# A three-block transformer kernel on one core: raw residual turned ahead of its norm, token tiles in rotation, heads in other slots, SSM decays on ScalarE

## The chip, the core and the metric

One core of a Trainium2 chip runs the whole program in one launch. The metric is the time of one execution on the device, in microseconds (us); the median of three executions of the kernel before is 2594.85 us (2593.03 to 2595.38). Five engines run side by side, each with its own stream of instructions taken in order: TensorE (PE, the matmuls; PEld is its weight load), VectorE (DVE), ScalarE (ACT), GpSimd (POOL) and SyncE (SP, which here only issues the weight DMAs). They meet at semaphores: an instruction that waits holds back all that stands behind it on its engine.

## The reference, cut to what matters

256 tokens, model width 2048, float32 throughout. First two layers with two kinds of attention each, then a mixer (Mamba-2 SSM beside a dilated-window attention), then a squared-ReLU MLP.

```python
for l in range(2):                                   # first block
    h = rms_norm(x, norm_g[l]); proj = h @ w_in[l]
    q_a, k_a, v_a, z_a, c_q, c_kv, k_r, z_b = split(proj)
    # 8 differential heads: w = softmax(q0 k0 + bias) - lam * softmax(q1 k1 + bias)
    o_a = rms_norm(w @ v_a, subln_g) * (1 - lambda_init) * silu(z_a)
    q_b = rms_norm(c_q, q_norm_g) @ w_uq             # latents: c_q, c_kv
    kv = rms_norm(c_kv, kv_norm_g) @ w_ukv           # k_nope, v_b
    # 8 MLA heads: softmax(q_nope k_nope + rope(q_rope) rope(k_r)) @ v_b
    o_b = (...) * silu(z_b)
    x = x + concat(o_a, o_b) @ w_out[l]
x = rms_norm(x, final_norm_g)

u = rms_norm(x, norm_mix_pre); z, xbc, dt_raw, q, k, v = split(u @ w_in_2)
xbc = silu(causal_conv4(xbc)); xs, bm, cm = split(xbc); dt = softplus(dt_raw + dt_bias)
for g in range(8):                                   # SSM groups of 4 heads, chunks of 128 tokens
    a_cs = cumsum(dt * a)
    decay = exp(where(i >= j, a_cs[i] - a_cs[j], -inf))
    y = ((C B^T) * decay) @ (x dt) + y_from_earlier_chunk + d_skip * x
    y = rms_norm(y * silu(z))                        # per group
y_att = dilated_attention(q, k, v)                   # 16 heads, three dilations mixed
x = x + rms_norm(concat(y, y_att) @ w_out_2, norm_mix_post)
f = relu(rms_norm(x, norm_mlp_pre) @ w_up); out = x + rms_norm((f * f) @ w_down, norm_mlp_post)
```

## The kernel before, in words

Every product with a weight matrix is made of three passes on TensorE: both operands are split into a high part, rounded to the PE's fast 32-bit format, and a low part that is the rest, and hi·hi, hi·lo and lo·hi are added up in PSUM. The weights come in 801 chunks (two rows of 128 by 512 columns, 512 KB for most) through a ring of four buffers. SP loads `raw`, ACT rounds it to `w_hi` (L850), DVE subtracts to get `w_lo` (L1205), PE uses both. A chunk is a **slot** of the schedule: when PE has done chunk j, ACT rounds chunk j+4, DVE splits it, and only then does each engine do the extra work that the tables give it in that slot. So extra work of DVE in a slot starts after a rounding and a split.

The GEMMs run unit by unit (512 output columns). A col unit (L397 to L399) leaves its output with features on partitions and streams 256 tokens per matmul, 24 matmuls a chunk; a row unit (L417 to L419) leaves tokens on partitions and streams 512 columns, 12 a chunk. Per layer: qk (4 col units), va_za (4 row), kr (narrow, for the rope key), c (2 row, the latents), zb (2 row), then with the normed latents uq_rope, nope, vb, and with the heads' outputs o_diff and o_mla. The mixer has qk2 (8 col), v2, z2, dt, conv (8 col), o_att, o_ssm; the MLP 16 up units (col) and 64 short down units (row).

Between GEMMs the input of the next ones has to be turned (features to partitions): `turn` (L451, L453) multiplies tiles by a diagonal matrix that holds the norm's factor, so it comes after the norm; ACT rounds the turned tile (L885), DVE makes the low part (L1240, L1246). Attention heads and SSM groups are hosted in the slots of GEMM units by tables (`DIFF_AT`, `MLA_AT`, `DIL_AT`, `SCAN_AT`): of a differential head score, turning of the probabilities (L464), application to the values (L472 to L474), turning of the output (L481). DVE does the maxima (L1281), the reciprocals and the finish of a head (L1471 for MLA), ACT the exponentials. Before any GEMM a bias table is built by sixteen matmuls (L492, eight heads) and sent through DRAM. In the SSM scan PE broadcasts the cumulated sums (L756), DVE takes differences and the minimum with 0 for each head and block (L1633, twelve a group), ACT takes the exponential of all (L1115), DVE multiplies by the masked C B^T (L1638), PE applies (L768 to L770), DVE adds and gates (L1609, L1615), ACT squares (L890), POOL takes the power, DVE scales (L1619). The convolution's taps read PSUM (L1591, L1600) and so hold the unit's banks.

Of the kernel before, what the change touches and what calls it, by code (L numbers as in the profile page):

```python
# [12 lines left out]
P = 128  # L13
# [36 lines left out]

def unit_order():

    for l in range(DEPTH):
        yield from ((("qk", l, i), UC) for i in range(4))
        yield from ((("va_za", l, i), UC) for i in range(4))
        yield ("kr", l), 2
        yield from ((("c", l, i), UC) for i in range(2))
        yield from ((("zb", l, i), UC) for i in range(2))
        yield ("uq_rope", l), 2
        yield from ((("nope", l, i), 2) for i in range(4))  # L60
# [20 lines left out]
for _key, _n in unit_order():  # L81
    UNITS[_key] = (len(UNITS), N_CHUNKS, _n)
    N_CHUNKS += _n


ACT_KEEPS_OUT = ("kr", "dt", "o_diff", "o_mla", "o_ssm", "down")
OUT_A = dict(zip(UNITS, itertools.accumulate(key[0] not in ACT_KEEPS_OUT for key in UNITS)))
OUT_V = dict(zip(UNITS, itertools.accumulate(key[0] != "up" for key in UNITS)))
KEYS = list(UNITS)


def offsets(*sizes):

    at, out = 0, {}
    for key, n in sizes:
# [9 lines left out]
DIAG = {("x", 0): 1, ("c", 0): 2, ("x", 1): 3, ("c", 1): 4, "pre": 5, "mlp": 6}  # L105

SQUARES = offsets((("x", 0), 1), (("c", 0), 1), (("o", 0), 4), (("c", 1), 1), (("o", 1), 8), ("post", 4),
                  ("mlp", 2 * T), ("end", T))


DIFF_AT = [(0, 3, 4, 7), (3, 7, 8, 11), (7, 11, 12, 14), (11, 14, 15, 17),
           (16, 19, 20, 23), (19, 23, 24, 27), (23, 27, 28, 30), (27, 30, 31, None)]
MLA_AT = [(0, 2, 3, 4), (1, 3, 4, 5), (3, 5, 6, 7), (4, 6, 7, 8),
          (8, 10, 11, 12), (9, 11, 12, 13), (11, 13, 14, 15), (12, 14, 15, 16)]
DIL_AT = [(16 * w + k, 16 * w + min(k + 2, 15), 16 * w + min(k + 3, 15))
          for w in range(2) for k in (0, 2, 4, 6, 8, 10, 11, 13)]

SCAN_AT = [(16 * w + a, 16 * w + b) for w in range(2) for a, b in ((1, 5), (5, 8), (9, 12), (12, 15))]
# [7 lines left out]
def build(nc, x, layer_c, w_in, w_uq, w_ukv, w_out, rel_table, block_c, rows_c, w_in_2,  # L126
          w_out_2, w_up, w_down, c_ident, c_tri, c_mask, c_bucket, c_rope, out):
    with ExitStack() as ctx:
# [11 lines left out]
        a_hi = sb("a_hi", [P, KT, S], F32R)  # L140
        a_lo = sb("a_lo", [P, KT, S], F32R)
        b_hi = sb("b_hi", [P, 8, S], F32R)
        b_lo = sb("b_lo", [P, 8, S], F32R)
# [9 lines left out]
        ARENA = 21 * 1024  # L153
# [13 lines left out]
        def flat(ap):  # L167
            return ap.rearrange("p a s -> p (a s)")

        pg = ctx.enter_context(nc.psum_tensor("pg", [P, 2, 2, 512], F32))  # L170
        pa = ctx.enter_context(nc.psum_tensor("pa", [P, 4, 512], F32))
        bias_dram = nc.dram_tensor("bias_scratch", (P, DH, 512), F32, kind="Internal").ap()


        landed = [sem(f"landed{s}") for s in range(RING)]
        ld_x, ld_table, ld_const, ld_layer, ld_bias = (
            sem(n) for n in ("ld_x", "ld_table", "ld_const", "ld_layer", "ld_bias"))
# [8 lines left out]
        squares, meaned, powered, diagonal = (  # L186
            sem("squares"), sem("meaned"), sem("powered"), sem("diagonal"))

        act_step, dve_step = sem("act_step"), sem("dve_step")
        consts_set, bias_made, bias_act, bias_dve = (  # L190
            sem("consts_set"), sem("bias_made"), sem("bias_act"), sem("bias_dve"))
# [12 lines left out]
        xs_turned, xs_copied, z_gate = sem("xs_turned"), sem("xs_copied"), sem("z_gate")  # L204
        cb_made, rows_made, decayed, scan_exp, masked, scan_x, scan_y, y_made = (
            sem(n) for n in ("cb_made", "rows_made", "decayed", "scan_exp", "masked", "scan_x",
                             "scan_y", "y_made"))
        y_gated, y_squared, scan_out = sem("y_gated"), sem("y_squared"), sem("scan_out")
        hidden_r, hidden = sem("hidden_r"), sem("hidden")
        gained, x_half, gain_free, x_out = sem("gained"), sem("x_half"), sem("gain_free"), sem("x_out")  # L210
# [4 lines left out]
        vec = cut(1024, DH, 512)  # L215
        bias = cut(19456, DH, S)
        diags = cut(18176, 4, P)
# [18 lines left out]
        sq_tmp = cut(12 * 1024, 2 * T, UNIT)  # L236
        gain_row = cut(18 * 1024, D)
# [10 lines left out]
        dA = cut(A + 4 * n2, T, SH)  # L248
        acs = cut(A + 5 * n2, 3, SH)
        aneg = cut(A + 7 * n2, SH)  # L250
        xbc = cut(4 * 1024, 32, S)
        xs = cut(17 * 1024, T, D)
# [8 lines left out]
        h_t = cut(0, 2, 2, UNIT)  # L261
# [5 lines left out]
        r1, r_keep, r2 = stat[:, 40:42], stat[:, 42:44], stat[:, 44:46]  # L267
# [5 lines left out]
        def turn_source(l):  # L273

            return [tok[:, t, 2048 + UNIT * l:2048 + UNIT * (l + 1)] for t in range(T)]

        vecs = bias_dram.rearrange("p h j -> (p h j)")
        skew = bass.AP(tensor=vecs.tensor, offset=vecs.offset + P - 1,
# [1594 lines left out]
```

## Time and profile before

| | us |
|---|---|
| median of three runs | 2594.85 |
| the profiled execution | 2596.44 |
| its span (first to last instruction) | 2594.8 |
| PE busy / DVE / ACT / POOL | 2484.2 / 1469.1 / 1142.8 / 51.2 |
| granted clock, mean | 0.982 |

The execution takes 1.64 us more than its span. Busy time of PE counts a matmul until its modelled end, so neighbours overlap; the spacing of starts is the better measure of what a matmul costs. The stages, by the ends of units on PE: first qk unit ends at 58.3, the four end at 127.4, vb ends at 383.1, o_mla at 499.8; the first qk unit of layer 1 ends at 537.1; o_mla of layer 1 at 978.2, the first qk2 unit at 1019.9; v2 at 1268.3, dt at 1397, conv runs from 1398.1 to 1601.9, o_att and the first o_ssm unit to 1773.3, o_ssm to 1838.6, the first up unit to 1884.9, and the last matmul to 2579.0.

### The profile page before, as it was taken

The page shows a single profiled execution, that of the slowest core. Times are in us where ns is not written, and L with a number is a line of the kernel's source. Part 1 is how long each engine was busy: PE and PEld are TensorE (multiplying, and loading weights), DVE is VectorE, ACT ScalarE, POOL GpSimd, SP SyncE. Part 2 cuts the span into 40 slices and gives each one's busy share as a digit, 9 for nine tenths or more (in the row PEclk, how much of TensorE's full clock was granted, in tenths as well). Part 3 has the DMA queues.
Part 4 walks back from the last instruction along what each step waited for, and adds up shares of the span by engine and source line. Part 5 has one row for each costly group of instructions (what it writes and reads, how often), then busy time and mean ns, then how long its engine had stood idle before and what let it go on. Part 6 is the DMA issues. An engine that isn't in the chain of part 4 may idle for free.

```text
span 2594.8 us, 36945 instructions
## 1 busy us (share of the span) xinstructions
PE 2484.2 (96%) x15360; PEld 2227.2 (86%) x15360; DVE 1469.1 (57%) x2214; ACT 1142.8 (44%) x1638; POOL 51.2 (2%) x75
## 2 busy tenths in 40 slices
PE   8999989999998998999999998999799999999997
PEld 6988878798887888998788998878799999989896
DVE  4446655544566555444455666775555555565555
ACT  3345544434454544334344333344444444444443
POOL 0000000000000000000000000210000000000000
PEclk9999999999999999999999999999899999999998
DMA  6665543456554454666554554335466656666663
GB/s 226 184 192 160 161 143 122 146 172 188 169 164 128 146 170 131 184 183 191 166 146 143 170 156 146 130 130 176 137 187 187 190 180 194 187 190 188 189 187 130
DMA packets 251314, 432.70 MB, mean 167 GB/s; under 512 B 27915, under 2 KB 53003, under 8 KB 250124
## 3 DMA queue, kind: packets, MB, share of 16 engines
q1 hardware_dynamic: 249216, 420.86, 54.2%
q0 software_dynamic: 832, 4.61, 0.5%
q10 hardware_dynamic: 1100, 4.88, 0.5%
q8 instruction: 121, 1.98, 0.3%
q14 instruction: 45, 0.37, 0.0%
HBM read 426.10 MB, written 4.19 MB: 166 GB/s over the span
## 4 chain that ended last, share of the span: by engine, by line
PE 59%; DVE 7%; ACT 2%; issue 1%; POOL 0%; ACTq 0%
PE pg L417 10%; PE pg L419 10%; PE pg L418 10%; PE pg L397 9%; PE pg L399 9%; PE pg L398 9%; DVE w_lo L1205 2%; DVE arena L1600 1%; DVE arena L1633 1%; ACT w_hi L850 1%; PE pa L451 1%; DVE arena L1591 0%; DVE arena L1638 0%; ACT arena L890 0%; ACT arena L1115 0%
## 5 line engine op out<-in xcount | busy, mean ns | idle before, releaser
L1205 DVE TENSOR_TENSOR w_lo<-raw,w_hi 128x1024 fp32r<-128x1024 f32 (+1 forms) x801 | 971.6, 1221 | 914.3 <-ACT w_hi L850 912.7
L850 ACT CAST w_hi<-raw 128x1024 fp32r<-128x1024 f32 (+1 forms) x801 | 830.7, 1044 | 1101.6 <-PE pg L399 536.5
L397 PE MATMUL pg<-a_hi,w_hi 128*128 128x256 f32 x2688 | 765.7, 285 | 8.6 <-DVE w_lo L1205 4.4
L399 PE MATMUL pg<-a_hi,w_lo 128*128 128x256 f32 x2688 | 761.7, 283 | 0.0
L398 PE MATMUL pg<-a_lo,w_hi 128*128 128x256 f32 x2688 | 761.6, 283 | 0.0
L397 PEld LDWEIGHTS pg<-a_hi,w_hi 128*128 128x128 f32 x2688 | 516.8, 192 | 10.8 <-DVE w_lo L1205 5.7
L398 PEld LDWEIGHTS pg<-a_lo,w_hi 128*128 128x128 f32 x2688 | 516.8, 192 | 0.5
L399 PEld LDWEIGHTS pg<-a_hi,w_lo 128*128 128x128 f32 x2688 | 516.6, 192 | 0.0
L417 PE MATMUL pg<-w_hi,a_hi 128*128 128x512 f32 x1200 | 481.5, 401 | 11.2 <-issue 4.2
L419 PE MATMUL pg<-w_hi,a_lo 128*128 128x512 f32 x1200 | 471.0, 392 | 0.0
L418 PE MATMUL pg<-w_lo,a_hi 128*128 128x512 f32 x1200 | 470.4, 392 | 0.0
L417 PEld LDWEIGHTS pg<-w_hi,a_hi 128*128 128x128 f32 x1200 | 227.5, 190 | 62.8 <-issue 9.7
L419 PEld LDWEIGHTS pg<-w_hi,a_lo 128*128 128x128 f32 x1200 | 226.9, 189 | 48.7
L418 PEld LDWEIGHTS pg<-w_lo,a_hi 128*128 128x128 f32 x1200 | 227.7, 190 | 45.0
L417 PE MATMUL pg<-w_hi,b_hi 128*128 128x512 f32 x640 | 255.6, 399 | 6.2 <-issue 6.2
L419 PE MATMUL pg<-w_hi,b_lo 128*128 128x512 f32 x640 | 251.2, 392 | 0.0
L418 PE MATMUL pg<-w_lo,b_hi 128*128 128x512 f32 x640 | 251.2, 392 | 0.0
L417 PEld LDWEIGHTS pg<-w_hi,b_hi 128*128 128x128 f32 x640 | 121.2, 189 | 31.3 <-issue 7.0
L419 PEld LDWEIGHTS pg<-w_hi,b_lo 128*128 128x128 f32 x640 | 121.1, 189 | 25.9
L418 PEld LDWEIGHTS pg<-w_lo,b_hi 128*128 128x128 f32 x640 | 121.2, 189 | 24.3
L899 ACT ACTIVATE arena<-arena,stat 128x128 f32<-128x128 f32 (+1 forms) x128 | 57.0, 446 | 104.0 <-DVE stat L1284 104.0
L1730 POOL TENSOR_TENSOR stat<-stat,minus_half 128x2 f32<-128x2 f32 (+1 forms) x33 | 23.7, 718 | 1769.4 <-DVE stat L1255 1769.4
(203 smaller groups left out, 1495.3 us busy)
## 6 DMA issues: line engine op xcount, KB each, us to landing
raw<-in_w_in SPq DMA_DIRECT2D x384, 512.0 KB
raw<-in_w_out SPq DMA_DIRECT2D x128, 512.0 KB
raw<-in_w_up SPq DMA_DIRECT2D x128, 512.0 KB
raw<-in_w_down SPq DMA_DIRECT2D x128, 512.0 KB
raw<-in_w_ukv SPq DMA_DIRECT2D x32, 256.0 KB
raw<-in_w_uq SPq DMA_DIRECT2D x24, 256.0 KB
arena<-in_rows_c POOLq DMA_DIRECT2D x3, 1024.0 KB, 6.6
xres<-in_x SPq DMA_DIRECT2D x2, 1024.0 KB, 6.9
```

The lines of the kernel that those rows point to most:

```text
L397: pe.matmul(o, wh, ah, start=first, stop=False, skip_group_check=True)
L398: pe.matmul(o, wh, al, start=False, stop=False, skip_group_check=True)
L399: ins = pe.matmul(o, wl, ah, start=False, stop=final, skip_group_check=True)
L417: pe.matmul(o, ah, wh, start=k == 0, stop=False)
L418: pe.matmul(o, ah, wl, start=False, stop=False)
L419: ins = pe.matmul(o, al, wh, start=False, stop=k == chunks * KC - 1)
L451: ins = pe.matmul(o, tile, diags[:, scaled - 1 + t, :], start=True, stop=True)
L850: act.copy(w_hi[:, s, 0:size[c]], raw[:, s, 0:size[c]]).then_inc(rounded, 1)
L899: ins = act.activation(scores[:, mm, a:b], scores[:, mm, a:b], ACT.Exp, bias=neg[:, k:k + 1], accum_out=den[:, k:k + 1])
L1205: dve.tensor_tensor(w_lo[:, s, 0:size[c]], raw[:, s, 0:size[c]], w_hi[:, s, 0:size[c]].bitcast(F32), ALU.subtract).then_inc(split, 1)
L1600: ins = dve.scalar_tensor_tensor(dst, ps[f][:, 0:S - j], bc[:, tap:tap + 1], dst, ALU.mult, ALU.add)
L1633: ins = dve.tensor_scalar(dec[:, r, blk * P:(blk + 1) * P], pa[:, 1 + r // 2, at:at + P], acs[:, blk, h:h + 1], 0.0, ALU.subtract, ALU.min)
```

## The change

It rewrites the schedule in one go. Line numbers here are those of the kernel after.

- **Norm behind the GEMM.** What is turned for qk, qk2 and up is the raw residual (`pe.transpose`, gain applied by ACT and DVE); most of it is turned inside the o_mla units that finish it. The norm's factor is a [128, 256] tile `scales`, made by two matmuls in the first unit (`spread_scales`), and multiplied in when PSUM is emptied. `x` comes in four DMA pieces per token half.
- **Wide units.** qk, qk2 and up (28 of them and the 4 first ones, 2048 triples of matmuls) hold high and low part side by side in one tile `a`, 24 tiles in rotation: a triple becomes a matmul of 512 columns and one of 256, with two weight loads in place of three.
- **Layer order.** c moves right behind qk, kr and zb behind va_za; latents are normed during va_za; DIFF_AT runs over kr, zb, uq_rope, nope and vb, MLA_AT over o_diff and o_mla. `late` keeps a split behind the emptying. The finish of a head on DVE moves from its apply slot to the slot after.
- **Mixer.** Dilated heads from the last v2 unit to the end of z2; conv inputs are copied to SBUF, one tap set per slot; y_att's and the scan's tiles are turned inside units. In the scan the cumulated sums come by DMA (512 KB a group, on POOL's queue) in place of the matmuls, and ACT makes the decays: Relu(a_j - a_i) twelve times (L1334) and Exp of the negative (L1339). DVE's steps of a group spread over three slots.
- **MLP.** The norm's factor of u is taken out of the squared ReLU and put at the end.

```diff
@@ tables
-MLA_AT = [(0, 2, 3, 4), (1, 3, 4, 5), (3, 5, 6, 7), (4, 6, 7, 8),
-          (8, 10, 11, 12), (9, 11, 12, 13), (11, 13, 14, 15), (12, 14, 15, 16)]
+MLA_AT = [(32 + s, 34 + s, 35 + s, 37 + s) for s in (1, 2, 4, 5, 7, 8, 10, 11)]
-SCAN_AT = [(16 * w + a, 16 * w + b) for w in range(2) for a, b in ((1, 5), (5, 8), (9, 12), (12, 15))]
+SCAN_AT = [(5, 8, 11), (8, 11, 14), (12, 15, 18), (16, 19, 22), (19, 22, 28), (23, 26, 29), (27, 30, 33),
+           (30, 33, 36)]
...
@@ PE
+            def wide_unit(key, tiles, hook=no_hook):
...
+                            pe.matmul(bank(key, f), wh, a[:, tiles[k], :, :].rearrange("p i s -> p (i s)"),
+                                      start=k == 0, stop=False, skip_group_check=True)
+                            ins = pe.matmul(bank(key, f)[:, 0:S], wl, a[:, tiles[k], 0, :], start=False,
+                                            stop=k == chunks * KC - 1, skip_group_check=True)
...
+            def spread_scales():
+                for t in range(T):
+                    ins = pe.matmul(pa[:, 0, t * P:(t + 1) * P], ones[:, :], diags[:, t, :], start=True, stop=True)
+                ins.then_inc(scales_made, 1)
...
@@ ACT, scan
-                    if slot == apply_at:
+                    if slot == apply_at + 1:
                         act.wait_ge(y_gated, g + 1)
...
                     if slot == score_at:
-                        act.wait_ge(decayed, g + 1)
-                        act.activation(dec, dec, ACT.Exp).then_inc(scan_exp, 1)
+                        act.wait_ge(rows_in, 16 * (g + 1))
+                        if g:
+                            act.wait_ge(scan_y, g)
+                        for r in range(HPG):
+                            h = g * HPG + r
+                            for blk, t in ((0, 0), (1, 1), (2, 1)):
+                                ins = act.activation(dec[:, r, blk * P:(blk + 1) * P],
+                                                     rows[:, r, t * P:(t + 1) * P], ACT.Relu,
+                                                     bias=acs[:, blk, h:h + 1], scale=-1.0)
+                        ins.then_inc(decayed, 1)
+                        act.wait_ge(decayed, g + 1)
+                        act.activation(dec, dec, ACT.Exp, scale=-1.0).then_inc(scan_exp, 1)
...
@@ DVE, MLA and scan
-                        if slot == apply_at:
+                        if slot == apply_at + 1:
                             dve.wait_ge(applied, g + 1)
...
+                    if slot == score_at + 2:
+                        dve.wait_ge(scan_exp, g + 1)
+                        dve.wait_ge(cb_out, g + 1)
+                        dve.tensor_tensor(dec, dec, c_m.unsqueeze(1).to_broadcast([P, HPG, 3 * P]),
+                                          ALU.mult).then_inc(masked, 1)
```

Two places where the order changes. First DVE among the MLA heads. Before, one slot of it (the kernel before; `arena<-pa,stat,arena` is the finish of a head, `arena,stat<-pa,masks` the maximum of a later one):

```order
L1205 TENSOR_TENSOR w_lo<-raw,w_hi 128x1024 [waits rounded]
L1471 SCALAR_TENSOR_TENSOR arena<-pa,stat,arena 128x128 [waits gate_a,out_turned,applied]
L1471 SCALAR_TENSOR_TENSOR arena<-pa,stat,arena 128x128
L1281 ISA arena,stat<-pa,masks 128x128 [waits p_turned,scored]
L1281 ISA stat 128x1
L1281 ISA arena,stat<-pa,masks 128x256
```

After, one slot of the same stretch:

```order
L1439 TENSOR_TENSOR w_lo<-raw,w_hi 128x1024 [waits rounded]
L1552 TENSOR_TENSOR a<-ps,a 128x256 [waits moved_hi]
L1727 SCALAR_TENSOR_TENSOR arena<-ps,stat,arena 128x128 [waits out_turned,applied]
L1727 SCALAR_TENSOR_TENSOR arena<-ps,stat,arena 128x128
L1548 RECIPROCAL stat<-stat 128x2 [waits exped]
L1439 TENSOR_TENSOR w_lo<-raw,w_hi 128x1024 [waits rounded,dve_step]
```

The rows look alike, but the finish (L1727) now belongs to the head that PE applied one slot earlier, and PE's application in that same slot waits for it, since both heads use one PSUM bank:

```order
L558 MATMUL ps<-arena 128x128 [waits finished,p_copied]
L559 MATMUL ps<-arena 128x128
L560 MATMUL ps<-arena 128x128
L639 MATMUL ps<-arena 128x128 [waits maxed]
L640 MATMUL ps<-arena 128x128
```

That is the application of the second head of a pair, right behind a chunk, and the score of a later one. Second, ACT in the scan, before (L890 is the square of the gated output, L1115 the exponential of the next group):

```order
L850 CAST w_hi<-raw 128x1024 [waits used,landed1]
L890 ACTIVATE arena,stat<-arena 128x256 [waits y_gated]
L890 ACTIVATE arena,stat<-arena 128x256 [waits act_step]
L850 CAST w_hi<-raw 128x1024 [waits used,landed2]
L1115 ACTIVATE arena<-arena 128x1536 [waits decayed]
L850 CAST w_hi<-raw 128x1024 [waits used,landed3]
```

And after:

```order
L987 CAST w_hi<-raw 128x1024 [waits used,landed1]
L1039 ACTIVATE arena,stat<-arena 128x256 [waits y_gated]
L1039 ACTIVATE arena,stat<-arena 128x256 [waits act_step]
L1334 ACTIVATE arena<-arena 128x128 [waits scan_y,rows_in]
L1334 ACTIVATE arena<-arena 128x128 x11
L1339 ACTIVATE arena<-arena 128x1536 [waits decayed]
L987 CAST w_hi<-raw 128x1024 [waits used,landed2]
```

The twelve Relu and the exponential now stand in one slot behind the squares, and in front of the next rounding. On DVE the steps of a group are spread:

```order
L1439 TENSOR_TENSOR w_lo<-raw,w_hi 128x1024 [waits rounded]
L1938 TENSOR_TENSOR arena<-arena,ps 128x512 [waits scan_y,scan_skip]
L1943 TENSOR_TENSOR arena<-arena 128x512 [waits y_made]
L1952 TENSOR_TENSOR arena<-ps,tri 128x128 [waits cb_made]
L1953 COPY arena<-ps 128x128
L1954 TENSOR_TENSOR arena<-ps,tri 128x128
L1439 TENSOR_TENSOR w_lo<-raw,w_hi 128x1024 [waits rounded]
L1502 TENSOR_SCALAR stat<-stat 128x2 [waits y_squared]
L1933 TENSOR_SCALAR arena<-arena,stat 128x256 [waits powered]
L1933 TENSOR_SCALAR arena<-arena,stat 128x256
L1439 TENSOR_TENSOR w_lo<-raw,w_hi 128x1024 [waits rounded]
```

What stood in one slot behind a single split (add and gate, mean, scale) stands now in two, with a further split, which waits for a rounding of ACT, in between.

## Rows read from the trace of the kernel before

**Rows 1.** The page, busy time by engine:

```profile
PE 2484.2 (96%) x15360; PEld 2227.2 (86%) x15360; DVE 1469.1 (57%) x2214; ACT 1142.8 (44%) x1638; POOL 51.2 (2%) x75
```

**Rows 2.** Waits of PE: total us, times, longest:

```profile
PE pa L451 <- DVE arena L1260: 46.2, 6, 13.1
...
PE pa L492 <- DMA arena<-in_rel_table: 6.3, 1, 6.3
...
PE pa L768 <- DVE arena L1638: 2.8, 4, 0.9
```

**Rows 3.** Windows: length, busy PE PEld DVE ACT POOL, clock, DMA share, GB/s:

```profile
0.00:58.30 58.30, 46.02 (x273) 37.02 (x274) 26.02 (x45) 22.80 (x35) 2.57 (x7) 1.00 0.68 233
58.30:127.40 69.10, 69.10 (x578) 69.10 (x577) 31.19 (x27) 26.59 (x27) 0.00 (x0) 1.00 0.65 183
127.40:383.10 255.70, 246.06 (x1278) 206.12 (x1276) 150.26 (x290) 127.50 (x230) 7.20 (x10) 0.99 0.56 162
383.10:499.80 116.70, 111.71 (x537) 93.36 (x536) 61.98 (x119) 51.50 (x94) 0.00 (x0) 0.97 0.44 144
499.80:537.10 37.30, 32.63 (x257) 32.46 (x257) 19.22 (x37) 16.22 (x29) 0.72 (x1) 0.91 0.42 124
978.20:1019.90 41.70, 32.17 (x258) 31.82 (x257) 20.92 (x41) 17.24 (x32) 1.41 (x2) 0.88 0.41 122
1268.30:1398.10 129.80, 123.72 (x643) 104.61 (x642) 66.06 (x168) 57.21 (x119) 0.00 (x0) 0.97 0.48 137
1398.10:1601.90 203.80, 195.44 (x1605) 194.07 (x1605) 134.52 (x213) 83.53 (x91) 0.00 (x0) 0.98 0.53 163
1601.90:1773.30 171.40, 159.97 (x869) 136.70 (x868) 123.67 (x245) 70.06 (x103) 29.49 (x41) 0.97 0.40 129
1773.30:1838.60 65.30, 65.30 (x289) 53.87 (x287) 36.59 (x36) 28.56 (x36) 0.00 (x0) 1.00 0.62 194
1838.60:1884.90 46.30, 33.17 (x258) 33.03 (x258) 25.18 (x41) 20.61 (x36) 1.93 (x3) 0.85 0.38 116
2579.00:2594.80 15.80, 0.10 (x1) 0.00 (x0) 10.56 (x7) 3.90 (x4) 0.71 (x1) 0.57 0.32 133
```

**Rows 4.** Lines by form: count, total us, mean ns of one, idle before:

```profile
L1205 DVE TENSOR_TENSOR w_lo<-raw,w_hi 128x1024 fp32r<-128x1024 f32 x796 | 968.2, 1224 | 907.7 <-ACT w_hi L850 906.1
...
L850 ACT CAST w_hi<-raw 128x1024 fp32r<-128x1024 f32 x796 | 827.6, 1047 | 1094.0 <-PE pg L399 536.5 <-PE pg L419 528.9 <-DMA raw<-in_w_in 13.8
...
L899 ACT ACTIVATE arena<-arena,stat 128x128 f32<-128x128 f32 x64 | 25.5, 399 | 104.0 <-DVE stat L1284 104.0
...
L1633 DVE TENSOR_SCALAR arena<-pa,arena 128x128 f32<-128x128 f32 x96 | 25.5, 340 | 0.0
...
L1730 POOL TENSOR_TENSOR stat<-stat,minus_half 128x2 f32<-128x2 f32 x31 | 21.7, 699 | 1763.9 <-DVE stat L1255 1763.9
...
L756 PE MATMUL pa<-tri,arena 128*128 128x128 f32 x128 | 15.6, 275 | 0.0
...
L1638 DVE TENSOR_TENSOR arena<-arena 128x1536 f32<-128x1536 f32 x8 | 14.1, 1758 | 12.4 <-ACT arena L1115 12.4
...
L492 PE MATMUL pa<-arena 33*128 33x512 f32 x16 | 14.0, 1067 | 6.3 <-DMA arena<-in_rel_table 6.3
...
L1115 ACT ACTIVATE arena<-arena 128x1536 f32<-128x1536 f32 x8 | 11.9, 1489 | 41.4 <-DVE arena L1633 41.4
...
L1471 DVE SCALAR_TENSOR_TENSOR arena<-pa,stat,arena 128x128 f32<-128x128 f32 x32 | 9.6, 342 | 0.0
...
L890 ACT ACTIVATE arena<-pa 128x128 f32<-128x128 f32 x32 | 8.7, 271 | 0.5
...
L890 ACT ACTIVATE arena<-arena 128x256 f32<-128x256 f32 x16 | 6.7, 417 | 28.1 <-DVE arena L1615 27.8
...
L1615 DVE TENSOR_TENSOR arena<-arena 128x512 f32<-128x512 f32 x8 | 5.5, 692 | 0.3
```

**Rows 5.** DMA issues: engine, count, KB, us to landing:

```profile
arena<-in_rows_c POOLq DMA_DIRECT2D x3, 1024.0 KB, 6.6
```

More of the change, by code:

```diff
@@ L329, in sp_program @@
                 for i in range(2):
-                    unit(("c", l, i), win, (8 + i) * UNIT)
-                for i in range(2):
                     unit(("zb", l, i), win, ZB_COL + i * UNIT)
@@ L951, in act_program @@
-                unit(("kr", l), none_out, late=True)
-                act.wait_ge(evac_v, OUT_V["va_za", l, 3])
-                act.wait_ge(evac_a, OUT_A["va_za", l, 3])
-                for t in range(T):
-                    ins = act.activation(tok[:, t, 1024:2048], tok[:, t, 1024:2048], ACT.Silu)
-                ins.then_inc(gate_a, 1)
-                def diff_slot(slot):
+                act.wait_ge(scales_out, l + 1)
+                r0 = r1[:, 0:1]
+                for i in range(2):
+                    unit(("c", l, i), rows_out(tok[:, 0, 2048 + i * UNIT:2048 + (i + 1) * UNIT], r0))
@@ L1063, in act_program @@
-            for i in range(4):
-                unit(("v2", i), rows_out(v2t[:, 0, i * UNIT:(i + 1) * UNIT]))
+                unit(("qk2", i), lows_out(qkT2[:, 4 * i:4 * i + 4, :]), pre_hook if i == 0 else no_hook)
+            act.wait_ge(scales_out, DEPTH + 1)
             def dil_slot(slot):
@@ L1135, in act_program, with ssm_hook @@
                 ins.then_inc(squares, 1)
-            for n in range(2 * T):
-                t, c = n // 2, slice(n % 2 * (D // 2), (n % 2 + 1) * (D // 2))
-                act.wait_ge(x_half, n + 1)
-                square(tmp3[:, t, c], xres[:, t, c], parts[:, t, n % 2:n % 2 + 1]).then_inc(squares, 1)
+            def ssm_hook(i, j):
+                if i == 0:
+                    scan_slot(4 * UC + j)
+                elif j == 1:
+                    mix_squares(i - 1)
+            for i in range(4):
+                unit(("o_ssm", i), none_out, lambda j: ssm_hook(i, j), late=i == 3)
@@ new lines, in dve_program, with o_mla_hook @@
+                for i in range(2):
+                    unit(("vb", l, i), rows_behind_head(tok[:, 1, i * UNIT:(i + 1) * UNIT], 4 * i + 3),
+                         lambda j: layer_slot(SLOT["vb"] + 2 * i + j))
+                for i in range(4):
+                    unit(("o_diff", l, i), add_out(xres, i), lambda j: layer_slot(SLOT["o_diff"] + 4 * i + j))
+                phase, col = (("x", 1), g_col) if l == 0 else ("pre", pre_col)
+                def o_mla_hook(i, j):
+                    layer_slot(SLOT["o_mla"] + 4 * i + j)
+                    if i and j in (1, 2):
+                        kp = 2 * (i - 1) + j - 1
+                        if kp == 0 and l == 0:
+                            dve.wait_ge(ld_layer, 32)
+                        turn_lo(phase, kp, kp % 4, col)
@@ L1671, in dve_program, with new_x @@
-            sum_parts(parts)
-            power(ss2, D)
-            make_diags(2)
+            mean(ss2, D)
+            gain_mix(tmp, 3).then_inc(gain_free, 1)
+            have_power()
+            def new_x(i):
+                c = slice(i * UNIT, (i + 1) * UNIT)
+                for t in range(T):
+                    ins = dve.scalar_tensor_tensor(xres[:, t, c], tmp[:, t, c], r_post[:, t:t + 1], xres[:, t, c],
+                                                   ALU.mult, ALU.add)
+                ins.then_inc(x_part, 1)
```

1686 lines of the change are left out of this document (982 added, 704 removed).

## The prediction

> **What bounds the kernel now.** I read the page's busy times first: PE is busy for 96% of the span, the next engine, DVE, for 57% [rows 1]. So time is what PE issues plus what it waits. Then PE's waits: the largest is the turning of a normed input behind its norm, 46.2 us in 6 places, up to 13.1 each; the bias table costs a first wait of 6.3; the SSM scan's wait for the masked decays is only 2.8 in all [rows 2]. Then the windows by stage, to see what each stage has beyond its matmuls [rows 3]. Two of them have no gap and give prices: three col units are 576 matmuls of 256 columns in 69.10 us, 0.120 us each, 23.03 a unit; three row units are 288 matmuls of 512 columns in 65.30, 0.227 each, 21.77 a unit and 2.72 a chunk. Last, single durations by line [rows 4]. Every sum below is PE's time in a stage, before and after.
>
> **Start, to the end of the first unit.** Before: 58.3 us, 23.0 of it the unit [rows 3]. Sixteen bias matmuls of 14.0 us become one (-13.1), the wait for the table, 6.3, goes [rows 2, 4]; the unit is 0.8 shorter (next paragraph). Two waits come in the unit's last third: PE waits for the diagonal, then for the spread factors; a square's read-out, mean, 0.70 of POOL and a copy behind DVE's split come to some 5.1 together. I allow 2.8 for the turns that now run among the first chunks at a clock not yet up. Sum -12.3. If x's pieces and the first weights land late it is -6.
>
> **Wide units.** A triple costs 3 x 0.120 = 0.360; a pair 0.227 + 0.120 = 0.347. That is 0.0132 us for 64 triples a unit, 0.84, and for the 28 units not in a window counted elsewhere -23.6. Its bounds are 0, if the smaller weight load bought nothing, and -28 x 2.5: with the 0.006 us per matmul between 0.120 and half of 0.227 as the load's share, nothing more than 0.84 can go, so I take it whole.
> The Trainium skill, "TensorE: Matmul & The Clock Gate", section "Step-by-step: what each phase is for", says that the next tile's weights load while this tile's matmul runs. By that rule a dropped load is worth nothing and the units stay at 23.0; the trace leans against it, with 0.120 where half of 0.227 is 0.1135, though PEld's 2227 us beside PE's 2484 [rows 1] show that most of a load is covered. The sum would be 2606 by the rule, 2582 by the rows.
>
> **First units behind a norm.** Layer 1's takes 37.3 us, qk2's 41.7 [rows 3]; the turning behind the norm goes (its waits are the large ones of rows 2). After: 22.2 for the unit, 1.8 for the two last turns, 5.1 for diagonal and factors, 1.7 of low clock: 31.0, and 1.3 more in qk2, where the factor is made from two norms. That is -6.3 and -9.4, -15.7 together. The first up unit takes 46.3 with the MLP's norm ahead; that norm now goes behind, the post norm and the new residual stay: I take -8.8.
>
> **Layers' middle.** Window 127.4 to 383.1 is 255.7 us [rows 3]. Its row units are 2 of c and 4 of va_za, 43.5 + 87.0, and all the rest (kr, zb, uq_rope, nope, vb with the heads' own matmuls) 108.0; so before lost 17.2, most of it turning latents. After, these turns stand inside slots. But eight heads now run through slots 0 to 31 without a break. DVE's work of a slot begins 1.05 (rounding) + 1.22 (split) after the chunk's end [rows 4], so a chain of score, maximum, exponential, weights, turning, copy, application, square, power, finish, turning takes 9 to 12 steps on three engines, and each head's turn and application come 3 and 4 slots of 2.7 us behind its score. Walking it through slot by slot I find PE waiting for `weighed`, `moved_lo` or `finished` 1.3, 2.1, 2.5, 3.6, 2.6, 4.8, 1.5 and 4.8 us: 23.2. Long waits are paid twice: the granted clock was 0.85 in the up window, which is 0.15 x 46.3 = 7 us, and 0.88 in qk2's, 5 us [rows 3]; I charge about 1.2 for each wait of over 3 us, here 4. 238.5 + 23.2 + 4 - 255.7 is +10; the walk gives +6.4 to +11.5, I take +9 a layer, +18. With no wait it would be -34.
>
> **Heads in o_diff and o_mla.** Window 383.1 to 499.8 is 116.7 [rows 3], 87.0 of it row chunks, 20.2 the heads' pieces: 107.2 without a wait. Added: three turns of the residual a layer, 2.6. The finish of a head moves one slot on (the order's fences show it): the second head of each of four pairs is applied in the slot in which DVE finishes the first, so PE waits 1.05 + 1.22 + 2 x 0.34, 2.9 us [rows 4], 11.6 a layer. With 1.2 for the later pieces and 3.5 of low clock: 126.1 at the top; I take 124.5, +7.75 a layer, +15.5. If the rounding ran ahead, each would be nothing: -9.5 a layer, -19.
>
> **Mixer.** z2 and dt take 129.8 [rows 3]; a head each two slots with its steps spread leaves 119.3, -10.5. conv takes 203.8 [rows 3], 8 x 23.0 = 184.3 of it matmuls; banks are now freed by one copy, and what stays is turns of 8.2: -11.3. If the copy of 1024 columns held the next unit, -3.
>
> **Scan.** Window 1601.9 to 1773.3 is 171.4 [rows 3]. Matmuls: five row units, 108.8, and 3.8 a group for scores, applications and a turn, 139.2 in all; L756's 128 matmuls, 15.6 busy [rows 4], go. Its cost lies in the chain of a group. After the chunk that follows an application: round 1.05, split 1.22, add and gate 2 x 0.69; ACT squares 1.05 and now, in the same slot, twelve Relu and the exponential 1.49; then the next rounding 1.05, a split 1.22 and the mask 1.76 [rows 4]. Relu with a bias has no row on this data: from below 0.271, from above 0.399 [rows 4]; I take 0.271, a plain ACT pass of that size, 3.25 a group. The sum is 13.4, and the mean, POOL's 0.70 and the scaling behind a further split add about 2: 15 to 16 us. PE has until its next application three chunks and a score, 9.3. So it waits 6 to 8, eight times: 199.5 by the walk, plus 10 of low clock, +38. Before, DVE did the differences (L1633, 0.34 each or less) in a slot whose other work was light, and PE's whole wait was 2.8. Bounds: with no wait -32; with Relu at 0.399 and the 512 KB of sums landing late (1024 KB took 6.6 [rows 5]) +65. Behind ACT's Relu stand the roundings of the next chunks, so PE's ring, four deep, is what keeps this from growing.
>
> **End.** The last window, 15.8 us [rows 3], has eight smaller pieces to store instead of two: -3.
>
> **Sum.** -12.3 - 23.6 - 15.7 - 8.8 + 18 + 15.5 - 10.5 - 11.3 + 38 - 3 = -13.7. The profiled execution took 2596.4 (span 2594.8 and 1.64 around it), 1.6 above the median; 2596.4 - 13.7 is 2582.7, against the median 2581.2. I give 2582.
>
> **Rivals.** (a) The new waits are mostly absorbed. All that I count as waits and low clock comes to 54 in the middle of layers, 31 among the MLA heads and 70 in the scan. Half of it gone gives 2582 - 77 = 2505. For it: before, the same chain of a group cost 2.8 us only [rows 2], and a walk adds worst cases in a row. Against: each step has its duration in rows 4, and engines keep their order.
> (b) Slower: ACT in the scan becomes the bound. At 0.399 for a Relu a group's chain is 1.5 longer, 12 in all, and a transfer of the sums that lands 3 to 4 us late in four groups adds 15: 2582 + 27 = 2609. It decides from the point at which the scan stage takes more than 223 us instead of 209. For it: one buffer for the sums, refilled only when the Relu are done. Against: half the bytes of a transfer that took 6.6.
> (c) A pair saves nothing: 2582 + 24 = 2606. Against it stand the two windows without a gap.
>
> **Numbers.** Forecast 0.50, (a) 0.25, (b) 0.20, (c) 0.05. A change under 0.2%, about 5 us, can't be told from none. Of the forecast's half, errors of some 20 us put 0.34 below 2589.7, 0.11 inside and 0.05 above 2600; (a) is all faster; (b) and (c) give 0.22 slower and 0.03 the same. So faster 0.59, same 0.14, slower 0.27. The likeliest case alone spans 2555 to 2608; the range reaches from 2505 for (a) to 2620 for (b) with longer waits in the layers too.
>
> **What would show it.** In the profile after: a first GEMM matmul near 11 us and the first unit's end near 46; wide units 0.84 shorter, 22.2; PE waits named `finished` or DVE's L1727 of about 2.9 us, four a layer; waits of 6 to 8 us in front of L906 (the application), eight times, with the Relu group (L1334) 3.3 long just ahead; no wait at the former turns. The forecast is wrong if PE's waits in the scan stay under 20 us in all, or if the units take 23.0, or if the layers' middle gets shorter than 250.

## The result and the profile after

The changed kernel is slower: 2671.57 us in the median of four runs (2668.68 to 2673.01), against 2595.11 of the kernel before beside it; the ratio is 1.0293, 95% interval 1.0275 to 1.0311. The forecast was 2582 in a range of 2505 to 2620, a small gain: it missed by 90 us, and the sign was wrong. The page's busy times, columns as in [rows 1]:

```profile
PE 2470.6 (92%) x13026; PEld 2111.0 (79%) x13026; DVE 1520.1 (57%) x2227; ACT 1174.8 (44%) x1727; POOL 65.2 (2%) x84
```

PE is busy 14 us less in a span 77 us longer: what was lost is waiting, and time at a low clock inside the busy time, not added work. PE's waits, columns as in [rows 2]:

```profile
PE ps L532 <- DVE arena L1933: 39.0, 7, 7.8
PE ps L480 <- DVE arena L1518: 37.5, 3, 31.9
PE ps L558 <- DVE arena L1727: 24.7, 8, 3.1
PE ps L558 <- DVE a L1552: 22.9, 6, 4.7
PE ps L906 <- DVE arena L1947: 17.5, 5, 8.4
...
PE ps L567 <- DVE arena L1695: 8.7, 4, 3.1
```

L532 is the turning of a scan group, L480 the first matmul of a wide unit, L558 the application of a head, L906 that of a group, L567 the turning of a head's output. One wait of 31.9 us stands out, and no step of the prediction has it. The stages after, columns as in [rows 3]:

```profile
0.00:144.50 144.50, 101.55 (x550) 86.71 (x551) 60.50 (x80) 49.65 (x65) 2.57 (x7) 0.89 0.68 181
...
144.50:417.20 272.70, 252.43 (x1260) 210.33 (x1259) 151.28 (x284) 133.42 (x234) 5.91 (x8) 0.96 0.53 153
417.20:547.40 130.20, 116.30 (x564) 95.63 (x563) 67.38 (x135) 57.16 (x107) 1.30 (x2) 0.97 0.42 131
...
1237.90:1445.40 207.50, 207.32 (x1027) 174.22 (x1026) 109.11 (x203) 93.39 (x154) 0.00 (x0) 1.00 0.58 167
1445.40:1638.30 192.90, 192.90 (x1615) 192.49 (x1614) 145.13 (x223) 88.79 (x99) 0.55 (x1) 1.00 0.59 172
1638.30:1866.80 228.50, 172.08 (x739) 144.12 (x737) 102.91 (x149) 99.00 (x199) 42.14 (x49) 0.81 0.35 115
...
1932.10:1971.30 39.20, 29.97 (x161) 25.90 (x161) 24.41 (x39) 19.49 (x40) 1.65 (x2) 0.83 0.48 138
```

In order: start to the end of the four qk units, layer 0's middle, its o units, v2 to dt, conv, scan, first up unit. Set against the ends of the same units before, in us:

| stage | predicted | measured |
|---|---|---|
| start, to the end of the four qk units | -14.8 | +17.1 |
| middle of the layers, both | +18 | +31.2 |
| o_diff and o_mla, both | +15.5 | +27.2 |
| qk of layer 1; qk2 | -8.8; -15.3 | -8.1; -10.6 |
| v2, z2, dt; conv | -10.5; -11.3 | -8.6; -11.7 |
| scan | +38 | +57.1 |
| first up unit; other 15 up units | -8.8; -12.6 | -7.0; -6.9 |
| end, behind the last matmul | -3 | -2.8 |

(The predicted figures spread the -23.6 of the wide units over their stages.) Most gains came nearly as forecast. The start lost where it should have gained, and the three stages that were forecast to lose lost more.

The 31.9 us are seen on ACT. The timeline of ACT and its DMA issues around the end of the first unit, kernel after (start, length, engine, line, in brackets the idle time before):

```profile
38.95 1.04 ACT L987 CAST w_hi<-raw 128x1024 fp32r<-128x1024 f32 x1 [2.01 <-PE ps L482]
39.90 0.57 ACT L1110 COPY arena<-ps 8x512 f32<-8x512 f32 x1
40.50 0.30 ACTq L1112 DMA_DIRECT2D bias_scratch<-arena  x1
40.83 5.16 ACTq L1086 DMA_DIRECT2D tri<-in_c_tri  x1
46.02 16.86 ACTq L1086 DMA_DIRECT2D masks<-in_c_mask  x1
62.90 4.68 ACTq L1086 DMA_DIRECT2D bc<-in_block_c  x1
67.61 4.60 ACTq L1086 DMA_DIRECT2D rope<-in_c_rope  x1
72.30 1.04 ACT L987 CAST w_hi<-raw 128x1024 fp32r<-128x1024 f32 x1 [31.83 <-issue]
```

ACT waits for nothing that the profile shows: its own DMA issues take 31 us, the one of `masks` alone 16.86, and the rounding behind them comes late, with the split, the copy of the scales and the second unit queued behind it. The store in front of them is slow too. GpSimd, which loads the table back, waits for it until 84.99, so a store issued at 40.50 took some 44 us to land:

```profile
84.99 0.95 POOL L2090 DMA_DIRECT2D arena<-bias_scratch  x1 [45.95 <-DMA bias_scratch<-arena]
```

### The profile page after: what moved, and what is told of

Same layout as the page of the kernel before. It is cut to its first block, busy times and chain, and to the rows that moved or that the text cites. A ratio compares the mean times of both kernels' runs of the same rounds, so it can differ in the third digit from the quotient of the medians.

```text
span 2671.5 us, 32523 instructions
## 1 busy us (share of the span) xinstructions
PE 2470.6 (92%) x13026; PEld 2111.0 (79%) x13026; DVE 1520.1 (57%) x2227; ACT 1174.8 (44%) x1727; POOL 65.2 (2%) x84
## 4 chain that ended last, share of the span: by engine, by line
PE 83%; DVE 6%; ACT 5%; issue 3%; ACTq 1%; DMA 1%; POOL 0%; SPq 0%; DVEq 0%; POOLq 0%
PE ps L480 18%; PE ps L501 14%; PE ps L502 14%; PE ps L503 14%; PE ps L482 9%; PE ps L460 3%; PE ps L461 3%; PE ps L462 3%; ACT w_hi L987 2%; DVE w_lo L1439 2%; ACTq L1086 1%; ACT arena L1334 1%; PE ps L532 1%; ACT arena L1048 1%; PE ps L558 1%
## 5 line engine op out<-in xcount | busy, mean ns | idle before, releaser
L480 PE MATMUL ps<-a,w_hi 128*128 128x512 f32 x2048 | 737.0, 404 | 45.2 <-DVE arena L1518 37.5
L501 PE MATMUL ps<-w_hi,a 128*128 128x512 f32 x1840 | 742.6, 404 | 0.0
L502 PE MATMUL ps<-w_lo,a 128*128 128x512 f32 x1840 | 725.7, 394 | 0.0
L503 PE MATMUL ps<-w_hi,a 128*128 128x512 f32 x1840 | 724.7, 394 | 0.0
L482 PE MATMUL ps<-a,w_lo 128*128 128x256 f32 x2048 | 579.7, 283 | 0.0
L480 PEld LDWEIGHTS ps<-a,w_hi 128*128 128x128 f32 x2048 | 389.7, 190 | 144.6 <-DVE arena L1518 38.5
L501 PEld LDWEIGHTS ps<-w_hi,a 128*128 128x128 f32 x1840 | 351.9, 191 | 75.3 <-issue 3.0
L503 PEld LDWEIGHTS ps<-w_hi,a 128*128 128x128 f32 x1840 | 350.7, 191 | 75.8
L502 PEld LDWEIGHTS ps<-w_lo,a 128*128 128x128 f32 x1840 | 351.9, 191 | 69.7
L482 PEld LDWEIGHTS ps<-a,w_lo 128*128 128x128 f32 x2048 | 392.0, 191 | 0.6
L460 PE MATMUL ps<-a,w_hi 128*128 128x256 f32 x640 | 185.7, 290 | 0.0
L461 PE MATMUL ps<-a,w_hi 128*128 128x256 f32 x640 | 182.6, 285 | 0.0
L462 PE MATMUL ps<-a,w_lo 128*128 128x256 f32 x640 | 182.5, 285 | 0.0
L460 PEld LDWEIGHTS ps<-a,w_hi 128*128 128x128 f32 x640 | 124.7, 195 | 1.6 <-issue 1.5
L461 PEld LDWEIGHTS ps<-a,w_hi 128*128 128x128 f32 x640 | 124.6, 195 | 0.0
L462 PEld LDWEIGHTS ps<-a,w_lo 128*128 128x128 f32 x640 | 124.3, 194 | 0.0
L558 PE MATMUL ps<-arena 128*128 128x128 f32 x96 | 22.2, 316 | 47.9 <-DVE arena L1727 24.7
L558 PEld LDWEIGHTS ps<-arena 128*128 128x128 f32 x96 | 17.7, 207 | 55.7 <-issue 28.4
```

The source lines that it names most:

```text
L460: pe.matmul(o, wh, ah, start=first, stop=False, skip_group_check=True)
L461: pe.matmul(o, wh, al, start=False, stop=False, skip_group_check=True)
L462: ins = pe.matmul(o, wl, ah, start=False, stop=final, skip_group_check=True)
L480: pe.matmul(bank(key, f), wh, a[:, tiles[k], :, :].rearrange("p i s -> p (i s)"), start=k == 0, stop=False, skip_group_check=True)
L482: ins = pe.matmul(bank(key, f)[:, 0:S], wl, a[:, tiles[k], 0, :], start=False, stop=k == chunks * KC - 1, skip_group_check=True)
L501: pe.matmul(o, ah, wh, start=k == 0, stop=False)
```

## Experiments

Ratios are to the kernel before on the same chip; times are medians.

**Constants first.** ACT's four loads ahead of the store.

```diff
+                        load_consts()
                         act.wait_ge(bias_made, 1)
...
                                       vec[0:DH, :].unsqueeze(1).to_broadcast([DH, P, 512])).then_inc(vec_out, 16)
-                        load_consts()
```

> The changed kernel with one edit: ScalarE issues the loads of the four constants ahead of the store of the bias table, in the same slot of the first unit, and not behind it. Theory (the issues are held in ScalarE's queue by the 2 MB store ahead of them): the 31.9 us wait in front of the second unit falls to about 3, the execution to about 2641. Rival (the four loads are slow because the weight stream fills the DMA engines, whatever stands ahead): the issues stay long, the wait stays over 20 us, 2665 or more.

2656.04, ratio 1.0229 (1.0212 to 1.0246). Same view:

```profile
40.63 0.36 ACTq L1086 DMA_DIRECT2D tri<-in_c_tri  x1
41.02 0.46 ACTq L1086 DMA_DIRECT2D masks<-in_c_mask  x1
...
43.08 0.32 ACTq L1113 DMA_DIRECT2D bias_scratch<-arena  x1
...
69.25 1.04 ACT L987 CAST w_hi<-raw 128x1024 fp32r<-128x1024 f32 x1 [9.89 <-DMA raw<-in_w_in]
75.19 1.04 ACT L987 CAST w_hi<-raw 128x1024 fp32r<-128x1024 f32 x1 [4.90 <-DMA raw<-in_w_in]
```

The hold is gone, as the theory said, but only 15.5 us came back: now weights land late, 9.89 and 4.90 us. **Store on GpSimd**, the constants where they were:

> The changed kernel with the store of the bias table issued by GpSimd, the constants staying where they are on ScalarE. Theory (the store ahead in the same queue holds the issues): ScalarE issues the constants in about 3 us in all, the wait goes, about 2641. Rival (the time of the first unit itself, or the weight stream, makes the loads' issue slow): the wait stays, about 2671.

2661.89, ratio 1.0255 (1.0240 to 1.0270). The issues on ACT take 0.36 to 0.52 us, so it is the store ahead in their queue that held them; the rounding still waits up to 14.4 us for weights, and the store, on GpSimd's queue, still lands 46 us after its issue. Theory and rival had named 2641 and 2671; it lies between. **Store in 16 pieces**, constants first, one `act.dma_start` of 8 repeats a slot in the second and third unit:

> The kernel with the constants loaded first, and the 2 MB store of the bias table cut into 16 pieces of 128 KB, one a slot of the second and third unit. Theory (with the hold in the queue gone, what is left of the start's loss is weights that land late because the store takes the DMA engines in one go, 15 us): the start stage falls from 129.3 to 113 to 118 us, 2640 to 2645. Rival (the weights are late because the ring never caught up after x and the first unit, and the store has nothing to do with it): the stage stays at 127 to 130, 2655.

2637.28, ratio 1.0161 (1.0145 to 1.0176). The start takes 113.6 us, 13.8 less than before, where -14.8 had been forecast. So both losses were the store's. **Why this store?** The one of before, 2 MB too, landed in 6.3 us:

```profile
bias_scratch<-arena ACTq DMA_DIRECT2D x1, 2048.0 KB, 6.3
```

It wrote one row of 16 KB from each of 128 partitions; the new one writes 128 rows of 2 KB from each of 8.

```diff
-                        act.dma_start(bias_dram.rearrange("p h j -> h p j"),
-                                      vec[0:DH, :].unsqueeze(1).to_broadcast([DH, P, 512])).then_inc(vec_out, 16)
+                        act.dma_start(small_dram, vec[0:DH, :]).then_inc(small_out, 16)
+                        act.wait_ge(small_out, 16)
+                        act.dma_start(bias_dram, bass.AP(tensor=small_dram.tensor, offset=small_dram.offset,
+                                                         ap=[[0, P], [512, DH], [1, 512]])).then_inc(vec_out, 16)
```

> The changed kernel, constants behind the store as there, but the 2 MB store of the bias table made from a 16 KB copy in DRAM, with the 128 repeats as the outermost dimension in place of the 8 heads (ScalarE waits some 2 to 3 us for the small copy first). It asks why the store holds the queue for 31 us where the one of the kernel before, of the same size, landed in 6.3. The Trainium skill, DMA: Bandwidth & Descriptors, section Rules for kernel authors, says that the outermost dimension sets how many DMA engines a transfer is spread over, so 8 heads confine it to 8. Theory (the outer 8 is the cause): the hold falls under 12 us, 2645 to 2655. Rival (the same number of 2 KB pieces in one queue holds the next issues, however they are ordered): the hold stays over 25 us, 2668 or more.

2643.27, ratio 1.0185 (1.0168 to 1.0201), constants still behind the store:

```profile
42.79 0.56 ACTq L1116 DMA_DIRECT2D bias_scratch<-bias_small  x1
43.39 0.61 ACTq L1088 DMA_DIRECT2D tri<-in_c_tri  x1
44.03 0.44 ACTq L1088 DMA_DIRECT2D masks<-in_c_mask  x1
```

No hold; the store lands in 10.9 us, and no weight comes late. But the edit changes three things: the outermost dimension (8 to 128), the source (SBUF to DRAM), and the size of a row. DMA packets of ACT's queue, kernel after and this run:

```profile
q10 hardware_dynamic: 2852, 4.88, 1.0%
```

```profile
q10 hardware_dynamic: 1980, 4.89, 0.5%
```

The 872 fewer are 1024 packets of 2 KB that became 128 of 16 KB, less 24 of the small copy. So the rival, which keeps the number of pieces, was not tested by this run. The rule of the Trainium skill, "DMA: Bandwidth & Descriptors", section "Rules for kernel authors", that an outermost dimension under 16 confines a DMA to at most that many engines, agrees with these times but is not isolated by them. The traces fit it: the store's landing is counted by 8 late updates of its semaphore in the kernel after, and by 16 in this run and in the kernel before. Eight outermost is not enough for a hold, though: the 16 pieces above have it too, with rows of 2 KB, and the first of them lands 3.8 us after its issue and holds nothing.

**MLA finish** back in the slot of the application (DVE's `slot == apply_at + 1` to `slot == apply_at`).

> The changed kernel with VectorE's finish of an MLA head moved back from the slot after its application to the slot of the application. Theory (the application of the second head of each pair waits a rounding, a split and the finish): the eight waits of 24.7 us in all go, and the low clock behind them, so 2640 to 2647. Rival (VectorE is then held until the output of the head before is turned, and its later split and maximum come late): the waits return at the scores or splits, 2660 to 2672.

2656.28, ratio 1.0234 (1.0218 to 1.0249): -15.3, with the o stage at 122.6 from 130.2 and 122.5 from 130.0. The 24.7 us of waits are gone; half comes back as a new wait of 12.5 us in six places, the output's turning behind the low part of the one before. Theory and rival each hold for half, and the time lies between theirs.

**Scan, three steps.** First the table alone:

```diff
-SCAN_AT = [(5, 8, 11), (8, 11, 14), (12, 15, 18), (16, 19, 22), (19, 22, 28), (23, 26, 29), (27, 30, 33),
-           (30, 33, 36)]
+SCAN_AT = [(5, 8, 11), (8, 11, 14), (11, 15, 18), (15, 19, 22), (19, 23, 26), (23, 27, 30), (27, 31, 34),
+           (31, 35, 38)]
```

> The changed kernel with another table of slots for the SSM scan: each group's score in the slot of the application of the group before, and an application four slots behind the score, so that ScalarE's twelve Relu stand ahead of the squares of the group before and not behind them. Theory (the loop from one application to the next, with the squares, the Relu, the exponential, a rounding and a split in it, sets the scan): eight rounds of about 18.5 us instead of 24 on the mean, the scan stage falls from 228 to 185 to 195 us, 2630 to 2640. Rival (the low granted clock alone makes the stage long, or PE's waits move to another step of the group): under 10 us.

2652.36, ratio 1.0217 (1.0202 to 1.0232); stage 213.0 from 228.5, less than half of what was expected: the Relu now stand in front of a rounding, the split, the gate and the scaling behind that, and PE waits 38.1 us for the scaling. The Relu wait 16.6 us for the loads of the sums here already. So then the mask a slot earlier (`score_at + 1`) and all turns but the last a slot later:

> The kernel with the scan's new table, and two more edits: VectorE masks one slot earlier (behind the gate of the group before and not behind its scaling) and PE turns a group's output one slot later. Theory (the scan's 23 us a group is a loop of steps whose last two, scaling and mask, are late for PE's turn and application): the loop comes near PE's own 14.7 us, the scan stage falls from 213 to 160 to 180, 2600 to 2620, and the granted clock there rises from 0.8 to over 0.9. Rival (the Relu and the exponential themselves, 5.1 us of ScalarE in front of a rounding, hold the ring whatever the order): the stage stays over 200, 2640 or more.

2653.23, ratio 1.0220 (1.0203 to 1.0237), stage 212.4: nothing gained, the theory missed. ACT's waits in the stage show the next late step:

```profile
ACT arena L1334 <- DMA arena<-sums_scratch: 48.5, 7, 9.2
```

The loads of the sums stand behind a wait on GpSimd for the scaling. Moved ahead of it:

```diff
                 ins.then_inc(scan_x, 1)
+                if g + 1 < SG:
+                    pool.wait_ge(decayed, g + 1)
+                    load_rows(g + 1)
                 if g:
                     power(stat[:, 30:32], stat[:, 28:30])
...
-                if g + 1 < SG:
-                    pool.wait_ge(decayed, g + 1)
-                    load_rows(g + 1)
```

> The kernel with the scan's new table, earlier mask and later turn, and one more edit: GpSimd issues the load of the next group's cumulated sums as soon as ScalarE's Relu have read the last ones, ahead of the power and of the skip product that wait for the scaling. Theory (with the order on ScalarE and VectorE mended, the Relu wait 48.5 us in 7 places for these loads, which stand behind a wait on GpSimd): the loads land before the Relu, the stage falls from 212 to 165 to 185, 2605 to 2625. Rival (Relu and exponential in front of a rounding hold the ring whatever the order): the stage stays over 200, 2640 or more.

2621.04, ratio 1.0094 (1.0079 to 1.0109), stage 180.3. The Relu's wait for a DMA, and PE's waits in the stage:

```profile
ACT arena L1334 <- DMA arena<-sums_scratch: 3.3, 1, 3.3
```

```profile
PE ps L532 <- DVE arena L1933: 15.5, 7, 3.1
PE ps L906 <- DVE arena L1947: 6.2, 1, 6.2
```

Steps of one loop were late one behind the other; twelve Relu and an exponential, still on ACT, do not keep the stage over 200, as the rival had it. No run has the early load without the new mask and turns, so what these two add to it is not shown.

**Differential heads**: in DIFF_AT the second and sixth head's output is turned one slot earlier (11 to 10, 26 to 25).

> The changed kernel with the output of two differential heads a layer (the second and the sixth) turned one slot earlier, so that it no longer stands in the slot in which the next head is applied. Theory (PE's application waits there for the low part of the tile just turned, some 3.8 us each): four waits of 15 us in all go, with the low clock behind them 15 to 22 us, 2650 to 2657. Rival (the wait moves to the finish that the turning needs): under 6 us, 2666 to 2672.

2662.40, ratio 1.0250 (1.0232 to 1.0268): -9.2 in the medians, between theory and rival; L558's wait falls from 22.9 to 9.5, L567's for the finish rises from 8.7 to 12.5.

**Together**: pieces, MLA finish, mask and turn, differential heads.

> All four repairs together: bias pieces, the finish of MLA heads in its old slot, the scan's table with mask and turn moved, the earlier turning of two differential heads. Theory (the losses are separate waits in separate stages, so they add): start 117, layers' middle 264 each, heads 122.6 each, scan 170, so 2671 - 28 - 14 - 15 - 58 is 2556, below the kernel before. Rival (each repair only moves PE's wait to the next late step): 2600 to 2625, not below the kernel before.

2598.78, ratio 1.0011 (1.0001 to 1.0020): the kernel before, in effect, and the rival's figure; the scan had gained 16 and not 58. With the early load:

> All repairs: the four together (2598.8) and the early load of the sums. Theory (the losses add): as much less as the run with the early load alone gains, 27 to 45 us, so 2555 to 2572, under the kernel before. Rival (PE's wait moves to the next late step of the group): 2590 or more, the same as before.

2570.33, ratio 0.9897 (0.9881 to 0.9914), as the theory had it. And with the MLA heads in their old slots, counted from the first o_diff slot:

> All five repairs, and the MLA heads in the slots that they had in the kernel before, counted from the first o_diff slot. Theory (the two o stages are 7.6 us longer than before because a head's output is turned two slots behind its application and so meets the next pair): 118 to 121 a layer instead of 124, 7 to 13 us in all under the run with five repairs. Rival (what is left there is the turning of the residual, 2.6 us, and low clock): no difference within 4 us.

2545.32, ratio 0.9806 (0.9792 to 0.9821), 25 us more, twice what the theory had; the two o stages give 23.6 of it (112.6 and 112.5 from 124.4 and 124.3). It beats both kernels. The scan's code is the same in the last three runs with the early load, and their profiled executions took 180.3, 184.6 and 176.4 us for it: a difference of a few us in one stage is no finding. The window of its first o stage, columns as in [rows 3]:

```profile
378.80:491.40 112.60, 111.37 (x564) 93.47 (x563) 67.02 (x135) 56.68 (x107) 1.31 (x2) 1.00 0.48 152
```

As many matmuls, 564, took 130.2 us in the kernel after; here the clock is 1.00 and nearly nothing is waited for.

## Why the prediction was wrong

Of the 90 us, 31.9 lie in the start, 19 in the scan, 13 in the layers' middles, 12 in the o units and 10 in qk2 and the later up units.

**Start (predicted -12.3 for the first unit, -14.8 for the stage).** The first unit came as forecast and better: its first GEMM matmul starts at 11.27 us, and it ends at 43.2 where 46 had been forecast. The step that failed stands behind it. The sum counted the sixteen bias matmuls as saved and left out what took their place: the same 2 MB, now written in 8 x 128 pieces by one DMA, with four loads moved behind it in ACT's queue. That is 31.9 us, and cutting the store gave 30.9 of it back. "If x's pieces and the first weights land late it is -6" looked at loads that SP issues, not at ACT's queue. The diff has the moved `load_consts()`; the store itself had a row in the DMA part of before, 6.3 us, and there nothing stood behind it.

**Waits: their sum was right, the low clock behind them was priced too low.** In the middle of layer 0 PE's waits came to 20.2 us by the profile (11.5 for a low part, 5.6 for latents, 3.1 for a finish) against 23.2 walked; among the MLA heads 3.1 us at the longest, 24.7 in eight, against 2.9 each; in the scan 56.5 against some 60. In the scan their place was wrong: all were to stand in front of L906, the application, but 39.0 stand at L532, the turn, which waits for the scaling, and 17.5 at L906. The chain of a group, after (ACT and DVE from the timeline):

```profile
1701.28 1.05 ACT L987 CAST w_hi<-raw 128x1024 fp32r<-128x1024 f32 x1 [9.29 <-PE ps L503]
1702.36 1.23 DVE L1439 TENSOR_TENSOR w_lo<-raw,w_hi 128x1024 fp32r<-128x1024 f32 x1 [8.42 <-ACT w_hi L987]
1703.50 0.68 DVE L1938 TENSOR_TENSOR arena<-arena,ps 128x512 f32<-128x512 f32 x1
1704.21 0.69 DVE L1943 TENSOR_TENSOR arena<-arena 128x512 f32<-128x512 f32 x1
...
1704.94 0.42 ACT L1039 ACTIVATE arena<-arena 128x256 f32<-128x256 f32 x1 [2.62 <-DVE arena L1943]
...
1705.90 3.60 ACT L1334 ACTIVATE arena<-arena 128x128 f32<-128x128 f32 x12
1709.53 1.48 ACT L1339 ACTIVATE arena<-arena 128x1536 f32<-128x1536 f32 x1
1710.92 1.98 ACT L987 CAST w_hi<-raw 128x1024 fp32r<-128x1024 f32 x2
1711.98 1.23 DVE L1439 TENSOR_TENSOR w_lo<-raw,w_hi 128x1024 fp32r<-128x1024 f32 x1 [6.48 <-ACT w_hi L987]
...
1714.12 0.61 DVE L1933 TENSOR_SCALAR arena<-arena,stat 128x256 f32<-128x256 f32 x2 [0.83 <-POOL stat L2078]
...
1716.81 0.88 DVE L1493 SCALAR_TENSOR_TENSOR a<-ps,bc,a 128x256 fp32r<-128x256 f32 x2 [0.95 <-ACT a L1034]
1717.61 1.75 DVE L1947 TENSOR_TENSOR arena<-arena 128x1536 f32<-128x1536 f32 x1
```

From the rounding behind the chunk to the mask's end it takes 18.1 us, where 15 to 16 were predicted. The twelve Relu took 3.60 and not 3.25, and the walk had left out that DVE makes the low part of the tile just turned (L1493) ahead of the mask. In this group PE, at the low clock, came to the application at 1720.57, later than the mask, and did not wait there: its wait had been 7.46 us at the turn.

The term that was mis-sized is the low clock: 10 in the scan, 4 and 3.5 a layer in the others, at about 1.2 for each long wait, a price that no row showed. In the scan the clock fell to the lower of its two levels nine times, each time during or right behind one of nine waits of PE of 3.1 to 8.4 us. One of these stretches, and the sum of the nine, columns as in [rows 3]:

```profile
1761.20:1771.50 10.30, 9.49 (x36) 8.42 (x37) 4.21 (x5) 0.84 (x2) 5.36 (x5) 0.50 0.43 150
...
sum 88.80, PE 63.20 PEld 55.58 DVE 43.64 ACT 19.89 POOL 32.21; mean PE 7.02 PEld 6.18 DVE 4.85 ACT 2.21 POOL 3.58
```

What this costs shows in the starts of row matmuls, before and after the clock rose at 1699.8 (PE from the timeline):

```profile
1698.22 0.63 PE L501 MATMUL ps<-w_hi,a 128*128 128x512 f32 x1
1698.65 0.63 PE L502 MATMUL ps<-w_lo,a 128*128 128x512 f32 x1
...
1700.57 0.39 PE L502 MATMUL ps<-w_lo,a 128*128 128x512 f32 x1
1700.79 0.39 PE L503 MATMUL ps<-w_hi,a 128*128 128x512 f32 x1
```

They start 0.43 us apart at the lower level (1.2 GHz) and 0.22 to 0.23 at the upper (2.4 GHz). So of 63.2 us of busy PE at the lower level about 30 were lost, 3.3 a wait. The 7 and 5 us that the prediction read from before count idle time too: PE was busy for only 5.8 of 13.7 us at the lower level in the first up unit, and for 3.2 of 10.2 in qk2's, some 3 and 1.5 us lost. In the scan it was busy for 63.2 of 88.8. By the same count of stretches the middles lost 10 and 7, and the o units 3 each, as charged: some 53 us in all, where 25 stood. A second term was too small beside it: length less matmuls without a wait, less waits, less low clock leaves 3 to 4 us in each of these five stages, matmul work that the sums (139.2, 238.5, 109.8) did not have. With nearly no wait and the clock at 1.00 the o units of the last run still have 111.4 us of busy PE, not 109.8. These shares are worked out from the trace; no run changed the clock alone.

**Wide units (-23.6).** Half: 22.6 us for most, 22.2 for one, against 23.0 before. Two windows of one unit each, after:

```profile
2148.50:2171.10 22.60, 22.60 (x130) 19.61 (x129) 11.00 (x10) 8.40 (x8) 0.00 (x0) 1.00 0.62 191
1971.34:1993.53 22.19, 22.19 (x131) 19.57 (x130) 13.49 (x14) 11.46 (x15) 0.00 (x0) 1.00 0.57 186
```

Both at full clock with no wait; the second is the forecast's 22.2. By their starts the matmuls of 256 columns are 0.117 us apart in both, those of 512 columns 0.237 in the first and 0.230 in the second; why is open. That a pair saves nothing is out either way, but whether the dropped weight load or the dropped matmul saves it is not told apart. In layer 1 the first unit took 25.9 and the second 27.3, where 31.0 and 22.2 had been forecast (the terms of the 31.0 add up to 30.8): the wait for the factors falls into the second unit.

**Rivals.** (a) fell: nearly all waits that were walked came. (b) named the scan, its place and its decision point of 223 us, which the 228.5 passed, but not its cause: the load was late once, 3.3 us, and twelve Relu took 3.60 us, against 3.25 in the forecast and 4.79 in (b). The late load came with the new table, 16.6 us and then 48.5. (c) fell. None of the forecast's three signs of being wrong came (PE's waits in the scan 56.5 and not under 20, units of 22.6 and not 23.0, middles of 272.7 and 269.8 and not under 250); they did not cover the start. What was right: the gains at layer 1's qk, qk2, z2, conv and the first up unit, within 5 us each, and the start once its store was cut.

## What to carry to other kernels

A schedule is a loop of steps: mending the latest one shows the next (the mask and turns gained nothing while the loads stood behind the scaling), so after an edit that gains nothing ask each engine of the loop what it waits for now. When waits are added to a stage, price the low clock behind them by the busy time that PE spends at the lower level in a trace with such waits: here 3.3 us a wait in the scan, where 1.2 was charged. When DMAs change their order or shape, walk the issuing engine's stream past each issue: here one transfer of 1024 rows of 2 KB held the next issue, and all compute behind it.

## What the hardware showed unexpectedly

A DMA issue held ACT for 16.86 us with nothing to wait for that the profile shows, behind a 2 MB store of 1024 rows of 2 KB with 8 outermost that took some 44 us to land. The same bytes in 128 rows of 16 KB, 128 outermost, landed in 10.9 us and held nothing; pieces of 128 KB with 8 outermost held nothing either. With no issue behind it (constants first) the slow store still kept ACT's rounding waiting for SP's weight loads, by 9.89 us at the longest.
